# Hybrid decoder step on eight cores: the sample's state rows go through DRAM to all partitions, and VectorE's work in the key pages is reordered

## The diff under test

`broadcast_rows` is gone. `turn_rows` forms three products per layer, with the sample's four columns as the weight and the identity as the moving side, into partitions 0 to 3, 32 to 35 and 64 to 67 of bank 5; it stands in the recurrence, behind the products of `wvl`. VectorE copies 68 partitions of it to SBUF, SyncE stores them to a DRAM scratch and, once the recurrence has read its weights (`dec`), loads each group of four rows back to all 128 partitions (three loads of 256 KB). `update` waits for these loads and reads SBUF. VectorE's order in the pages is changed, `prompt_squares` on ScalarE follows (pages 3 and 5 instead of 5 and 6), and the load of the final gain, whose place in SBUF the rows take, moves behind the update of the last layer.

```diff
         ps = ctx.enter_context(nc.psum_tensor("ps", [P, 8, 512], F32))
 
         gatescr = nc.dram_tensor("gatescr", (16, SEQ), F32, kind="Internal").ap()
+        rowscr = nc.dram_tensor("rowscr", (3 * 32, P), F32, kind="Internal").ap()
         ident = cst[:, K_ID:K_ID + P]
         ones = one[:, 0:P]
         tri = cst[:, K_TRI:K_TRI + 384]
...
         latT, latN = lat0, lat1
         sqd = [btok[:, :, :].rearrange("p a n -> p (a n)"), QR[:, :, :].rearrange("p a t -> p (a t)")[:, 0:512]]
         ctxr = gates_all[:, :, :].rearrange("p a t -> p (a t)")[:, 0:256]
+        turned = rows[0:2 * 32 + HEADS, 1920:2048]
+        state_rows = dec_all[:, :].rearrange("p (k n) -> p k n", k=3)
         sample_rows = rows[:, 0:1024].rearrange("p (a n) -> p a n", a=4)
 
 
...
         weighted = sig("weighted")
         st_mm, st_out = sig("masked_mm", 6), sig("masked_out", 6)
         seg_out, seg_exp, seg_w, ry_mm = (sig(f"rec_{x}", 12) for x in ("seg", "exp", "weights", "y"))
-        gs_saved, ac_in, nm_in, mt_in = sig("gate_rows_saved", 48), sig("acum_in", 16), sig("nmx_in", 16), sig("m_in", 16)
+        gs_saved, ac_in, nm_in, mt_in = sig("gate_and_state_rows_saved", 64), sig("acum_in", 16), sig("nmx_in", 16), sig("m_in", 16)
         ry_out, em_out = sig("rec_out", 8), sig("rec_emm", 4)
         fin_mm, fin_out, fin_saved = sig("fin_mm", 3), sig("fin_out", 3), sig("fin_saved", 48)
 
...
         latT_in = [sig(f"latT{i}_in", 16 * 4) for i in range(4)]
         latN_in, kr_in = sig("latN_in", 16 * PAGES), sig("rotary_in", 16 * PAGES // 2)
         mk_in, mv_in, st_in, st_saved = sig("memk_in", 16), sig("memv_in", 16), sig("states_in", 32), sig("states_saved", 32, 32)
-        row_mm, mem_mm, rot_mm, nq_used = sig("row_mm", 3), sig("mem_mm", 4), sig("rotary_mm"), sig("nstate_q_used")
+        row_in, mem_mm, rot_mm = sig("state_rows_in", 48), sig("mem_mm", 4), sig("rotary_mm")
 
         mem_read, row_saved = sig("mem_read", 3), sig("row_saved", 3)
         em_inv, gated_p = sig("rec_inverse"), sig("prompt_gated", 2)
...
                 sp.wait_ge(*st_saved(l, 0))
                 sp.dma_start(states[:, 0, 0, :], one("ssm", l)).then_inc(st_in.sem, 16)
                 sp.dma_start(states[:, 0, 1, :], one("mlC", l)).then_inc(st_in.sem, 16)
+
+            def save_state_rows(l):
+
+                sp.wait_ge(*tok_dve(l, 3))
+                sp.dma_start(rowscr[0:2 * 32 + HEADS], turned).then_inc(gs_saved.sem, 16)
 
             def load_tables():
 
...
                 else:
                     sp.wait_ge(*tok_mm(l, 7))
                     load_gate_rows(emm, 12, 4, mt_in)
+                    save_state_rows(l)
                     sp.wait_ge(*pj_mm(l, IN_TILES))
                     load_cache()
+                if l == LAST:
+                    save_state_rows(l)
                 sp.wait_ge(*ry_mm(l, 12))
                 if l < LAST:
                     load_states(l)
-                else:
-                    for g in range(2):
-                        sp.dma_start(fin_g[g * GROUP:g * GROUP + OWN_N, :],
-                                     d["final_gain"][g].partition_broadcast(OWN_N)).then_inc(fin_in.sem, 16)
+                sp.wait_ge(*gs_saved(l, 64))
+                for k in range(3):
+                    sp.dma_start(state_rows[:, k, :], rowscr[32 * k:32 * k + HEADS].rearrange("h n -> (h n)").partition_broadcast(P)
+                                 ).then_inc(row_in.sem, 16)
                 sp.wait_ge(*fin_out(l, 3))
 
                 sp.dma_start(one("o_ssm", l), A1[:, 1536:2048]).then_inc(fin_saved.sem, 16)
...
                 sp.wait_ge(*fin_saved(l, 48))
                 sp.wait_ge(*ns_in(l, 1))
                 sp.dma_start(one("o_ns", l), par[:, C_N0:C_ST]).then_inc(saved.sem, 16)
+                if l == LAST:
+                    sp.wait_ge(*st_new(l, 1))
+                    for g in range(2):
+                        sp.dma_start(fin_g[g * GROUP:g * GROUP + OWN_N, :],
+                                     d["final_gain"][g].partition_broadcast(OWN_N)).then_inc(fin_in.sem, 16)
                 sp.wait_ge(*saved(l, 80))
                 sp.wait_ge(*conv_saved(l, 16))
                 sp.sem_inc(layer_free.sem, 1)
...
                 pe.wait_ge(*mem_read(l, 3))
                 nc.tensor.transpose(ps[:, 7, P:2 * P], sample_rows[:, 2, 0:P], ident).then_inc(mem_mm.sem, 1)
 
-            def broadcast_rows(l, k):
-
-                if k == 1:
-                    pe.wait_ge(*nq_used(l, 1))
-                mlq_now = mlq_o[:, :, OWN:OWN_N] if l == LAST else mlq[:, :, SEQ:T]
-                for i in range(4):
-                    of = (xc[:, 4 + i, SEQ:T], mlk[:, i, SEQ:T], mlq_now[:, i, :])[k]
-                    last = mm(ps[:, 4 + k, i * P:(i + 1) * P], of.broadcast_to([P, P]), ident, start=True, stop=True)
-                last.then_inc(row_mm.sem, 1)
+            def turn_rows(l):
+
+                mlq_now = mlq_o[:, :, OWN] if l == LAST else mlq[:, :, SEQ]
+                for k, of in enumerate((xc[:, 4:8, SEQ], mlk[:, :, SEQ], mlq_now)):
+                    last = mm(ps[32 * k:32 * k + HEADS, 5, 0:P], of, ident, start=True, stop=True)
+                return last
 
             def context(l):
 
...
                                                    xc[:, 4 + h, m * P:(m + 1) * P], ident)
                 last.then_inc(tok_mm.sem, 1)
                 for h in range(HEADS):
-                    last = mm(ps[:, 5, 384 + h * NB:384 + (h + 1) * NB], wvl[:, h, :], pt[:, 8 + h, SEQ:T],
-                              start=True, stop=True)
-                last.then_inc(tok_mm.sem, 1)
+                    mm(ps[:, 5, 384 + h * NB:384 + (h + 1) * NB], wvl[:, h, :], pt[:, 8 + h, SEQ:T],
+                       start=True, stop=True)
+                turn_rows(l).then_inc(tok_mm.sem, 1)
                 later(l, 27, 5)
 
                 pe.wait_ge(*tok_dve(l, 2))
...
                 mm(ps[:, 5, 0:HEADS * NB], ones, pre[:, 0, :], start=True, stop=True).then_inc(nq_mm.sem, 1)
                 for j in range(PAGES):
                     page_keys(l, j)
-                    if j < 3:
-                        broadcast_rows(l, j)
                     if j == TURN_AT:
                         sample_turned(l)
                     if j == VALUES_AT:
...
 
                 act.wait_ge(*gated_p(l, 1 + part))
                 y, n = (yo, OWN) if l == LAST else (xc, SEQ)
-                fn(nsq_last[1 - part][:, :, 0:n], y[:, 8 * (1 - part):8 * (1 - part) + 4, 0:n], ACT.Square,
-                   scale=((1 + part) * P) ** -0.5)
+                fn(nsq_last[part][:, :, 0:n], y[:, 8 * part:8 * part + 4, 0:n], ACT.Square, scale=((2 - part) * P) ** -0.5)
 
             def sample_squares(l):
 
...
                         act.wait_ge(*mem_read(l, 1))
                         fn(sample_rows[:, 1, :], ps[:, 7, 256:512], ACT.Exp, bias=mem_m[:, 1:2], scale=X_SCALE,
                            accum_out=mem_m[:, 2:3]).then_inc(row_saved.sem, 1)
-                    if j in (5, 6):
-                        prompt_squares(l, j - 5)
+                    if j in (3, 5):
+                        prompt_squares(l, j // 2 - 1)
                     if j == 7:
                         sample_squares(l)
                         save_states(l)
...
             def update(l, s):
 
                 st = states[:, 0, s, :].rearrange("p (h n) -> p h n", h=4)
-                dve.wait_ge(*row_mm(l, 3 if s else 1))
+                if s == 0:
+                    dve.wait_ge(*row_in(l, 48))
                 for h in range(HEADS):
-                    row = ps[:, 4, h // 2 * P:h // 2 * P + P] if s == 0 else ps[:, 5, h * P:(h + 1) * P]
+                    row = state_rows[:, s, (h if s else h // 2) * P:][:, 0:P]
                     last = stt(st[:, h], row, (dtx if s == 0 else wv)[:, 0, h:h + 1], st[:, h], ALU.mult, ALU.add)
                 dve.drain()
                 for h in range(HEADS):
-                    row = ps[:, 4, 256 + h // 2 * P:256 + h // 2 * P + P] if s == 0 else ps[:, 6, h * P:(h + 1) * P]
+                    row = state_rows[:, 2, h * P:(h + 1) * P] if s else state_rows[:, 0, 256 + h // 2 * P:256 + h // 2 * P + P]
                     last = product_sum((ysa if s == 0 else ysb)[:, 0, h:h + 1], st[:, h], row, dtmp[:, h * P:(h + 1) * P])
                 if s:
                     last.then_inc(st_new.sem, 1)
...
                 def state_inputs():
 
                     dve.wait_ge(*tok_mm(l, 7))
+                    copy(turned, ps[0:2 * 32 + HEADS, 5, 0:P])
                     tt(wv[:, :, :].rearrange("p b h -> p h b"), ps[:, 5, 384:384 + 4 * NB].rearrange("p (h b) -> p h b", h=4),
                        gb[:, 1].rearrange("p b h -> p h b"), ALU.mult).then_inc(tok_dve.sem, 1)
 
...
                 tt(n0, n0, s8(1), ALU.add)
                 dve.drain()
                 tt(s8(0), n0, mlq_sample(l), ALU.mult).then_inc(ns_in.sem, 1)
+                gate_prompt(l, 0)
                 dve.wait_ge(*nq_mm(l, 1))
```

(13 more changed lines are left out.)

## What the kernel has to compute

```python
# SSD, one step: the state of each head, and its output
h_new = exp(a * dt) * h + (dt * x) outer B        # (head, 64, 128)
y     = h_new . C                                 # dot product along the 128
# mLSTM, one step
c_new = decay * C_mat + (i_gate * v) outer k      # (head, 128, 128)
num   = c_new . q                                 # dot product along the 128
# past tokens of latent attention, per page of 128 tokens
k_nope = rms_norm(latent @ w_uk)                  # its root mean square needs the sum of squares
```

## Where the time went without the edit

| what | value |
|---|---|
| median of 3 runs | 593.52 us (593.17 to 596.46) |
| the profiled execution: time, span of its slowest core | 592.37 us, 590.5 us |
| spans of the eight cores | 579.0 to 590.5 us |
| PE busy, slowest core | 567.2 us (96%) |
| DVE, ACT, POOL busy | 237.9, 177.3, 143.9 us |
| chain that ended last: PE, ACT, DMA, DVE, issue | 86, 5, 3, 3, 2% |
| granted TensorE clock, mean of the slowest core | 0.990 |

### Its profile

One profiled execution on the slowest core, in us unless ns is written; L12 is line 12 of the kernel. 1 busy time (PEld: TensorE's weight loads), 2 busy tenths in 40 slices (PEclk: granted clock), 3 DMA queues, 4 the chain that ended last, 5 costly groups with the idle time before them and its releaser, 6 DMA issues.

```text
span 590.5 us, 7919 instructions; the slowest of 8 cores (579.0 to 590.5 us)
## 1 busy us (share of the span) xinstructions
PE 567.2 (96%) x3013; PEld 435.2 (74%) x3013; DVE 237.9 (40%) x706; ACT 177.3 (30%) x409; POOL 143.9 (24%) x199
## 2 busy tenths in 40 slices
PE   4999999999999999999999999999999997998996
PEld 2888888758777778788787888888675554787842
DVE  2422386111114755554751123322485335425531
ACT  2011623021325533248460000011630353254520
POOL 1111114002215014203520112214510256315510
PEclk9999999999999999999999999999999998799999
DMA  8666695445325016535312545799899889982620
GB/s 187 218 185 193 169 315 168 147 143 174 127 79 181 20 36 165 177 108 176 101 44 71 149 137 162 209 304 275 226 305 269 278 265 235 317 264 62 234 98 10
DMA packets 31304, 103.08 MB, mean 175 GB/s; under 512 B 5614, under 2 KB 7966, under 8 KB 28962
## 3 DMA queue, kind: packets, MB, share of 16 engines
q0 software_dynamic: 20016, 71.32, 40.2%
q1 hardware_dynamic: 10630, 30.14, 16.5%
q10 hardware_dynamic: 620, 1.12, 0.5%
HBM read 97.43 MB, written 5.12 MB: 174 GB/s over the span
## 4 chain that ended last, share of the span: by engine, by line
PE 86%; ACT 5%; DMA 3%; DVE 3%; issue 2%; DVEq 1%; SPq 0%; ACTq 0%
PE ps L781 29%; PE ps L1490 10%; PE ps L878 7%; PE ps L1022 5%; PE ps L1046 5%; PE ps L817 3%; PE ps L743 3%; PE ps L1506 2%; PE ps L809 2%; PE ps L1087 2%; DMA ring<-in_weights 2%; DMA xT<-in_xT 2%; PE ps L758 1%; PE ps L1123 1%; PE ps L866 1%
## 5 line engine op out<-in xcount | busy, mean ns | idle before, releaser
L781 PE MATMUL ps<-uT,ring 128*128 128x257 f32 x768 | 174.7, 382 | 1.9 <-ACT pt L1705 0.9
L781 PEld LDWEIGHTS ps<-uT,ring 128*128 128x128 f32 x768 | 143.7, 190 | 27.5 <-issue 4.4
L569 POOL DMA_DIRECT2D ring<-in_weights x59 | 32.4, 549 | 253.2 <-PE ps L781 177.4
L878 PE MATMUL ps<-wk,lat 128*128 128x260 f32 (+1 forms) x256 | 60.5, 385 | 2.5 <-ACT QR L1621 1.6
L1490 PE MATMUL ps<-pt,ring 128*128 128x257 f32 x256 | 57.4, 382 | 0.4 <-DVE pt L2749 0.3
L878 PEld LDWEIGHTS ps<-wk,lat 128*128 128x128 f32 x256 | 47.2, 190 | 9.9 <-ACT QR L1621 1.8
L1490 PEld LDWEIGHTS ps<-pt,ring 128*128 128x128 f32 x256 | 47.9, 189 | 8.3 <-DVE pt L2749 0.7
L574 POOL DMA_INDIRECT lat<-in_lat,lat_rows x32 | 32.6, 1018 | 45.4 <-DMA o_n<-lat 22.1
L1580 ACT ACTIVATE scr<-ps,ones_and_eps 128x514 f32<-128x514 f32 (+5 forms) x16 | 11.7, 732 | 83.6 <-PE ps L789 44.5
L574 POOL DMA_INDIRECT lat<-in_latT,lat_rows x32 | 32.3, 1008 | 10.8 <-issue 9.4
L1691 ACT ACTIVATE pt<-ps 128x257 f32<-128x257 f32 x18 | 6.9, 382 | 88.1 <-PE ps L781 88.1
(11 more groups left out here) (518 smaller groups left out, 811.2 us busy)
## 6 DMA issues: line engine op xcount, KB each, us to landing
ring<-in_weights POOLq DMA_DIRECT2D x85, 512.0 KB
lat<-in_weights SPq DMA_DIRECT2D x8, 1024.0 KB, 7.1
pt<-in_weights POOLq DMA_DIRECT2D x13, 512.0 KB
xT<-in_weights POOLq DMA_DIRECT2D x11, 512.0 KB
lat<-in_memT SPq DMA_DIRECT2D x2, 1024.0 KB, 5.6
wsm<-in_wsm SPq DMA_DIRECT2D x2, 1024.0 KB, 10.3
states<-gatescr SPq DMA_DIRECT2D x2, 1024.0 KB, 10.0
lat<-in_weights POOLq DMA_DIRECT2D x2, 1024.0 KB
```

Source lines behind the costliest of these rows:

```text
L569: pool.dma_start(ring[:, at % 2, a * 1024:a * 1024 + wide], weights[:, a * 1024:a * 1024 + wide]).then_inc(slot_in[at % 2][a].sem, 16)
L781: last = mm(ps[:, bank, 0:T], w[:, k, :], u3[:, k, :], start=k == 0, stop=k == KT - 1)
L878: last = mm(ps[:, 2 * (j % KEY_SETS) + half, 0:260 - first], latT[:, j, c * P:(c + 1) * P], wk[:, 2 * c + half, first:260], start=c == 0, ...
```

## Expected

The prediction took PE to set the pace in the key pages: 5.3 us leave, 1.3 us return in the recurrence, net -4.0 us, and VectorE's order gives 0.3 us. The sum, -4.3 us, gives 589.2 us, range 586.6 to 592.6 us.

## Timing with the edit

New time over old: 1.013, so slower.

The changed kernel takes 1.013 times the time before, with a 95% interval of 1.007 to 1.019: its compared executions are 599.25 to 602.11 us (median 600.19) beside 591.94 to 596.46 us (median 593.17). The forecast was 589.2 us with a range of 586.6 to 592.6 us.

A forecast was written before the change was run, and what follows sets the result against it.

The forecast's parts named there:

- 5.3 us leave PE's path: Key pages of two layers: six groups of eight broadcast passes at 0.89 us each leave PE, 5.3 us.
- 1.3 us come back in the recurrence: Recurrence: three new PE products per layer, bounded by six passes at 0.11 us, add 0.67 us a layer, 1.3 us in all.
- VectorE's order gives 0.3 us: First layer's key pages: a gating product moved ahead mostly removes PE's 0.83 us wait for a square; 0.3 us counted.
- The rows land about in time in the first layer, and far ahead in the last: Row loads before update: first layer, three quarters of the bytes about in time; last layer, issued far ahead of the update.
- The strongest way to the other side: First layer's loads queue, land 6 us late, VectorE stands in update, PE stops two pages on: about 595.5 us; no separate chance.
- The sum of 4.3 us as a gain of the whole kernel: Whole kernel: PE's net -4.0 us and VectorE's order -0.3 us give -4.3 us, 589.2 us.

## Looking back

### Why the prediction was wrong

The forecast was 4.3 us faster, by the products that PE is relieved of; the kernel became 1.3% slower. The main cause is the three loads of each layer that spread the rows over the partitions. Each reads the same 2 KB of DRAM once for each of the 128 partitions; while they run, the DMA engines of core 5 stand at a share of 0.99 to 1.10 and move 76 to 104 GB/s. With the same bytes loaded from 128 addresses the kernel took 593.7 us, 0.5% above the one before. The slow loads cost twice, and each of the two is enough to eat the gain:

- **The update waits for them.** On core 5 the last of them took 14.54 us in the first layer and 17.21 us in the last. VectorE, which stands in the update, does not sum squares, so ScalarE's buffers and PE's banks stay full: 6.3 us of wait became 4.5 us of idle PE, and then a stretch at half the clock. With the saves of the prompt's states put back ahead of the loads, and the wait kept, PE stood 6 to 10 us in the pages of each layer on every core, and all had first pages of 44.1 to 48.5 us beside 35.7 to 37.0 us before. The time of that kernel, 625.4 us and more, includes low clock on up to six cores, far behind the first stall; its cores at a clock of 0.96 or more had spans of up to 598.8 to 613.3 us, beside 591.2 us at most before.
- **They delay the saves behind them.** The three saves of the prompt's states (514 KB) stand behind the loads on SyncE's queue. The gathers by token wait for these and started at 287.18 us instead of 274.43 us on core 5. On four cores of one die ScalarE then stood up to 8.9 us for something that the profile doesn't name. With the wait for the rows taken away the kernel still took 598 to 606 us beside 590.57 us; with the saves then moved ahead of the loads it took 590.08 us; and with no loads but the gathers held back by 9 to 11 us it took 606 to 611 us. So the delay makes this loss, with the traffic or without it.

The steps one by one:

- *5.3 us leave PE's path.* Right for the pages. Without the loads the undisturbed cores have pages of 32.9 and 31.2 us, beside 35.6 and 33.9 us when PE spreads the rows: 2.7 us in each layer, 5.4 in all.
- *1.3 us come back in the recurrence.* Twice what it measured. After the products of `wvl` PE's chain has 0.33 us for the three new products on core 1 (from 229.63 to 229.96 us), so 0.7 us in two layers. A weight of four columns loads in 88 ns beside 190 ns.
- *VectorE's order gives 0.3 us.* Not visible in the time: 590.55 us with the order alone beside 590.57 us. It is visible in the pages: five of the eight cores before had 0.7 to 1.0 us of idle PE in the first layer's, and with the order alone one had 0.2 us and the others none; the median went from 36.5 to 35.6 us.
- *The rows land about in time in the first layer, and far ahead in the last.* This is the step that failed. I took the 10.0 us that 1 MB of gate rows needed from a scratch and counted three quarters of the bytes as quicker, as if nothing stood ahead of them and as if pieces of 2 KB went as fast as pieces of 8 KB. But 1.5 MB of memory cache and states had been issued within 5 us ahead of the first of them, and the pieces that all read one 2 KB took 380 ns each on average, where the 8 KB pieces of the gate rows, also read from one place 128 times, took 309 ns. In the last layer I looked at the issue of the load, not at the store ahead of it: the weights still kept the engines full (share of 0.97 to 1.01 from 513 to 525 us before), the store took 8.16 us and the loads 17.21 us, so that the rows came at 545 us for an update that stood at 535 us before; VectorE waited 9.3 us. The forecast had put this wait at nothing, and it had no term for the saves behind the loads.
- *The strongest way to the other side* had the mechanism of the first half: loads queued behind other transfers land 6 us late in the first layer and the update holds up the sums. The wait measured 2.4 to 6.3 us there. Its 595.5 us was short of 600.19 us; it had only the first layer, no clock, and not the saves.
- *The sum of 4.3 us as a gain of the whole kernel.* Even without the loads the kernel took 589.96 us beside 590.57 us, ratio 0.9987 (0.9955 to 1.0020). The sum was right for a typical core and wrong for the metric, which is the slowest of eight: over the compared executions the median core's span went from 584.1 to 580.0 us, but the longest one only from 588.7 to 588.1 us. In the profiled execution single cores stand in their pages (36.9 us on the longest beside 32.9 on the undisturbed ones), and such stalls set the maximum of eight. Some 0.6 us is also given back between the pages and the next layer (62.5 us beside 61.9, medians of the cores). How much each of these takes was not isolated. At best, with the traffic present, the saves first and an update that reads none of the rows, 0.4% were kept (0.9961, 0.9927 to 0.9996).

Two pages of the Trainium skill bear on this. "DMA: Bandwidth & Descriptors", section "Queues, rings and completion order", says that SyncE's transfers share one row of rings and that each DMA engine takes descriptors in ring order. The trace agrees: three saves, issued about 1 us later than before but behind 768 KB of slow reads, were seen as landed some 12 us later. "TensorE: Matmul & The Clock Gate", section "What's actually happening", says that the idle state is the one at 1.2 GHz, and that activity releases the throttle. The trace agrees in the stall: after PE had worked 1.5 of 6 us the granted clock was 0.50, and 24 passes took 8.50 us, where 24 x 0.217 = 5.2 us is their pace in the chain at full clock (1.74 us for 8). Not every low stretch stands behind idle PE: on core 5 before the granted clock was 0.50 from 511 to 517 us with PE busy for all of the 6 us, and in the kernel with the saves first it was 0.81 on cores 0 to 5 from 300 to 450 us with PE busy for 149.44 us (core 0). What held these two down was not isolated.

Open: what holds the four cores when the gathers start late. ScalarE stands up to 9.2 us with the loads kept but unread and up to 14.7 us with the gathers held back and no loads, then VectorE, PE and at last GpSimd stand too, and nothing that the profile names ends it. In the changed kernel and in both variants it struck one die's cores only. The kernel before has the same stall in small: VectorE and ScalarE of core 5 stood from 538 to 542 us. No run isolated it further.

### What to carry to other kernels

Before a spread of rows is taken from PE and given to DMA, time the landing where it will be issued, behind what is on the queue at that moment, and with its source repeated; then place it so that its reader comes later than that, in every stage that has it. Look also at who stands behind it on the same queue: another engine's wait for a save behind the new load can cost as much as the wait for the load itself. And when an in-order engine serves both a side task and the sums that free PE's buffers, a late input of the side task is a late PE.

### What the runs showed of the hardware

- Reading one 2 KB source 128 times into the partitions moved 76 to 104 GB/s with all DMA engines busy (core 5, 276 to 282 us), 380 ns on average for a 2 KB piece. The same pieces from 128 addresses, with other loads among them, moved 323 to 328 GB/s at 93 ns a piece, and landed after 8.7 us instead of 13.6 us (medians of a core). A repeated source is not slow as such: an 8 KB source read 128 times took 309 ns a piece, and with other transfers beside it 377 to 380 GB/s were moved.
- Gathers by token that started 13.6 us after the first page product, instead of 3.0 to 4.5 us, and with no other change to the traffic, stopped the engines of four cores of one die: ScalarE for up to 14.7 us at once, PE for 4.5 to 9.7 us in the first layer's pages. The other die ran the same late train without a stall (32.9 us of pages on each of its cores).
- After a stretch of 6 us in which PE worked 1.5 us the granted clock was 0.50. It was 0.50, too, over 6 us on core 5 before, from 511 us on, with PE busy throughout these and the 9 us ahead of them. And it was 0.81 over 150 us on six cores, with PE busy for 149.44 us (core 0), in the variant whose update waits and whose saves go first. The spans of these six were 625.8 to 630.5 us, beside 611.3 and 613.3 us of the two that had 1.00 in these 150 us.
